# Row sums, index queries and index keys of the first pass moved inside it; first x chunk in four transfers, first weights split by two engines

### What does this kernel compute?

```python
h = rms_norm(x, norm_g)
(aq, ak, av, az, iq, ik, iw, pu, pz, gq, gk, gv, gg, gz) = split_columns(h @ w_in)
# A: per query, keys chosen by an indexer: 4 heads x 64, shared key, top 256
s = relu(einsum('bqhd,bsd->bqhs', iq, ik))
score = where(causal, einsum('bqhs,bqh->bqs', s, iw), -inf)
_, idx = top_k(score, 256)            # then softmax attention, 6 heads x 64, QK-norm
# B: causal pooling over windows 2, 4, 8, 16, minus identity, then a linear map
# C: gated linear attention, 4 heads, d_k 48, d_v 96, per-head output RMSNorm
y = concat([ya * silu(az), yb * silu(pz), yc * silu(gz)]) @ w_out
return x + y
```

### What was edited?

The first chunk of x comes in four transfers of 128 x 256 and is rounded piece by piece; w_a's first chunk is loaded ahead of it and split by ScalarE and VectorE in place of GpSimd; norm_g is loaded from ScalarE's queue. The row sums go from the last k of the first pass (bank 0) to the one before it (bank 7), and GpSimd makes rstd in the middle of its weight splits. The last k takes in the index queries, the first half of the key transposes and the query transposes. All index dot products come before `shared_tile(0)`, by halves. The square sums of the last four key tiles are squared in one ScalarE instruction and reduced in one VectorE instruction at search step 2; the scaled gated-attention tiles and the normed query are made before the mask; `turn_keys` is one slot later.

```diff
-NORMS_IN = {1: (0, 1), 2: (2, 3), 4: (4, 5), 6: (6, 7)}
-NORM_AT = (4, 5, 7, 8, 12, 13, 16, 17)
+FIRST = 4
+PIECES = [(0, n * S // FIRST, (n + 1) * S // FIRST) for n in range(FIRST)]
+PIECES += [(k, 512 * half, 512 * half + 512) for k in range(1, K) for half in range(2)]
+NORMS_IN = {1: (0, 1), 2: (2, 3), 3: (4, 5), 5: (6, 7)}
+SUM_AT = 2
+NORM_AT = (5, 6, 8, 9, 12, 13, 16, 17)
...
-WARM = 6
+WARM = 5
...
+        def pieces(i):
+            return FIRST // 2 * (i + 1) if i < 2 else FIRST + i - 1
...
+                if i == RAW:
+                    sp.wait_ge(w0_split, 1)
+                elif i > RAW:
+                    sp.wait_ge(w_ready, i - RAW)
...
-            sp.dma_start(norm_g[:, :], d["norm_g"]).then_inc(first_in, 16)
-            for k in range(K):
+            load_w(0)
+            for n, (_, first, end) in enumerate(PIECES[:FIRST]):
+                sp.dma_start(x_raw[:, first // 512, first % 512:first % 512 + end - first],
+                             d["xT"][0:P, first:end]).then_inc(first_x[n], 16)
+            for k in range(1, K):
                 load_w(k)
                 for half in range(2):
                     i = 2 * k + half
                     if i >= 8:
-                        sp.wait_ge(hT_ready, i - 7)
+                        sp.wait_ge(hT_ready, pieces(i - 8))
                         sp.wait_ge(x_squared, i - 7)
                     sp.dma_start(x_raw[:, i % 8, :], d["xT"][k * P:(k + 1) * P, 512 * half:512 * half + 512]).then_inc(xT_in[i % 8], 16)
             sp.dma_start(w_iq[:, :, :], d["w_iq"]).then_inc(iq_in, 16)
-            for i in range(K, 2 * K):
+            for i in range(K, K + 3):
                 load_w(i)
             for name, dst in (("const", const[:, :]), ("qgain", qgain[:, :]), ("kgain", kgain[:, :]), ("gain_o", gain_o[:, :]),
                               ("w_gate", wg[GP:GP + RANK, :]), ("b_gate", wg[GP + RANK:GP + RANK + 1, :]),
                               ("valid", valid[:, :])):
                 sp.dma_start(dst, d[name]).then_inc(const_in, 16)
+            for i in range(K + 3, 2 * K):
+                load_w(i)
...
+            def index_queries():
+                pe.wait_ge(a_kept, 1)
+                pe.wait_ge(wiq_split, 1)
+                for k in range(K):
+                    last = three(bank[0][:, 0:IH * IDIM], hT_hi[:, k, tiles(OWN)], hT_lo[:, k, tiles(OWN)], wiq_hi[:, k, :],
+                                 wiq_lo[:, k, :], k == 0, k == K - 1)
+                last.then_inc(iq_made, 1)
+            def turn_index_keys(half):
+                pe.wait_ge(const_in, SMALL)
+                pe.wait_ge(a_kept, 4 * half + 4)
+                for i in range(4):
+                    last = nc.tensor.transpose(bank[2 + half][0:IGW, tiles(i)], a_tok[:, 4 * half + i, 0:IGW], ident)
+                last.then_inc(ikgT_made, 1)
+            def turn_index_queries():
+                pe.wait_ge(iq_kept, 1)
+                pe.wait_ge(a_kept, 2)
+                for h in range(IH):
+                    last = nc.tensor.transpose(bank[1][0:IDIM, tiles(h)], iq_tok[:, h * IDIM:(h + 1) * IDIM], ident)
+                last.then_inc(iqT_made, 1)
             for k in range(K):
-                pe.wait_ge(w_ready, k + 1)
+                if k == 0:
+                    pe.wait_ge(w0_split, 1)
+                else:
+                    pe.wait_ge(w_ready, k)
                 for t in range(T):
-                    if t % 4 == 0:
-                        pe.wait_ge(hT_ready, 2 * k + t // 4 + 1)
+                    if k == K - 2 and t == T - 1:
+                        pe.wait_ge(ms_ready, 1)
+                    if k == 0 and t % 2 == 0:
+                        pe.wait_ge(hT_ready, t // 2 + 1)
+                    elif t % 4 == 0:
+                        pe.wait_ge(hT_ready, pieces(2 * k + t // 4))
                     last = three(bank[t][:, 0:WA], hT_hi[:, k, tiles(t)], hT_lo[:, k, tiles(t)], wa_hi[:, k, :], wa_lo[:, k, :],
                                  k == 0, k == K - 1)
                     if k == K - 1:
                         last.then_inc(a_made, 1)
-                    if k == K - 1 and t == 0:
+                    if k == K - 2 and t == T // 2 - 1:
                         pe.wait_ge(sq_added, 2 * K)
                         for u in range(T):
-                            last = mm(bank[0][:, SSC + u:SSC + u + 1], sq_sum[:, tiles(u)], ones[:, :], start=False, stop=(u == T - 1),
+                            last = mm(bank[T - 1][:, SSC + u:SSC + u + 1], sq_sum[:, tiles(u)], ones[:, :], start=False, stop=(u == T - 1),
                                       skip_group_check=True)
                         last.then_inc(ss_made, 1)
-            pe.wait_ge(a_kept, 1)
-            pe.wait_ge(wiq_split, 1)
-            for k in range(K):
-                last = three(bank[0][:, 0:IH * IDIM], hT_hi[:, k, tiles(OWN)], hT_lo[:, k, tiles(OWN)], wiq_hi[:, k, :], wiq_lo[:, k, :],
-                             k == 0, k == K - 1)
-            last.then_inc(iq_made, 1)
-            pe.wait_ge(const_in, SMALL)
-            for t in range(T):
-                pe.wait_ge(a_kept, max(t + 1, 4))
-                last = nc.tensor.transpose(bank[2 + t // 4][0:IGW, tiles(t % 4)], a_tok[:, t, 0:IGW], ident)
-                if t % 4 == 3:
-                    last.then_inc(ikgT_made, 1)
-            pe.wait_ge(iq_kept, 1)
-            pe.wait_ge(a_kept, T)
-            for h in range(IH):
-                last = nc.tensor.transpose(bank[4][0:IDIM, tiles(h)], iq_tok[:, h * IDIM:(h + 1) * IDIM], ident)
-            last.then_inc(iqT_made, 1)
+                    if k == K - 1 and t == T // 2 - 1:
+                        index_queries()
+                        turn_index_keys(0)
+                    if k == K - 1 and t == T - 3:
+                        turn_index_queries()
+            turn_index_keys(1)
...
-            def dots(h):
+            def dots(h, half):
                 pe.wait_ge(iq_split, 1)
-                pe.wait_ge(ik_split, 2)
+                pe.wait_ge(ik_split, half + 1)
                 if h >= 2:
                     pe.wait_ge(dots_relu, h - 1)
-                for half in range(2):
-                    cols = slice(512 * half, 512 * half + 512)
-                    last = three(bank[(6, 4)[h % 2] + half], iq_hi[0:IDIM, h, :], iq_lo[0:IDIM, h, :], ik_hi[0:IDIM, cols],
-                                 ik_lo[0:IDIM, cols], True, True)
-                last.then_inc(dots_made, 1)
-            shared_tile(0, 0, K - 2)
-            dots(0)
-            dots(1)
-            shared_tile(0, K - 2, K)
-            dots(2)
-            pe.wait_ge(gg_kept, 2)
-            own_chunk(0)
-            dots(3)
-            own_chunk(1)
+                cols = slice(512 * half, 512 * half + 512)
+                last = three(bank[(6, 4)[h % 2] + half], iq_hi[0:IDIM, h, :], iq_lo[0:IDIM, h, :], ik_hi[0:IDIM, cols],
+                             ik_lo[0:IDIM, cols], True, True)
+                if half == 1:
+                    last.then_inc(dots_made, 1)
+            for half in range(2):
+                dots(0, half)
+                dots(1, half)
+            for h in range(2, IH):
+                dots(h, 0)
+                dots(h, 1)
+            shared_tile(0)
             for s in range(SLOTS):
                 if s == 1:
                     shared_tile(s, 0, 2)
-                    own_chunk(OWN_FIRST[s])
+                    pe.wait_ge(gg_kept, 2)
+                    for m in range(OWN_FIRST[s] + 1):
+                        own_chunk(m)
                     gate_logits(0)
...
-                if 5 <= s <= 10:
-                    turn_keys(s - 5)
+                if 6 <= s <= 11:
+                    turn_keys(s - 6)
...
+            act.dma_start(norm_g[:, :], d["norm_g"]).then_inc(first_in, 16)
             run(rsum[:, 0:1], nc.const_aps.tensor(0.0, [P, 1]), ACT.Copy)
+            act.wait_ge(w_in[0], 16)
+            run(wa_hi[:, 0, :], raw[:, 0, 0:WA], ACT.Copy).then_inc(w0_rounded, 1)
             act.wait_ge(first_in, 16)
+            for n, (_, first, end) in enumerate(PIECES[:FIRST]):
+                act.wait_ge(first_x[n], 16)
+                run(hT_hi[:, 0, first:end], flat(x_raw[:, 0:2, :])[:, first:end], ACT.Copy, scale=norm_g[:, 0:1]).then_inc(hi_ready, 1)
...
+            def round_index_keys(half):
+                act.wait_ge(ikgT_made, half + 1)
+                run(ik_hi[0:IDIM, 512 * half:512 * half + 512], bank[2 + half][0:IDIM, :], ACT.Copy).then_inc(ik_rounded, 1)
+            act.wait_ge(rstd_ready, 1)
+            for t in range(T // 2):
+                keep_first(t)
             act.wait_ge(iq_made, 1)
             run(iq_tok[:, :], bank[0][:, 0:IH * IDIM], ACT.Copy, scale=r_own).then_inc(iq_kept, 1)
-            for half in range(2):
-                act.wait_ge(ikgT_made, half + 1)
-                run(ik_hi[0:IDIM, 512 * half:512 * half + 512], bank[2 + half][0:IDIM, :], ACT.Copy).then_inc(ik_rounded, 1)
```

(170 more changed lines are left out.)

### What does the profiler show before the change?

How to read it: one execution, slowest core, us unless ns; L and a number is a source line. 1 busy time by engine, 2 the same in 40 slices (tenths; PEclk the granted TensorE clock), 3 DMA queues, 4 the chain that set the end, 5 groups by cost and what they waited for, 6 DMA issues and landing times.

```text
span 240.6 us, 3768 instructions; the slowest of 8 cores (234.5 to 240.6 us)
## 1 busy us (share of the span) xinstructions
PE 225.4 (94%) x1325; PEld 199.4 (83%) x1325; DVE 181.9 (76%) x331; ACT 123.2 (51%) x233; POOL 174.5 (73%) x161
## 2 busy tenths in 40 slices
PE   7699999999999999999899999953999999999994
PEld 6488888999689899999789989943788888999773
DVE  0499996249999999999999999999459895551122
ACT  2665583054566776536583749960525464522210
POOL 1589559879986996999997877899999998000020
PEclk9889999999999999999999999996559999999999
DMA  5999823853543354232334532661783996011002
GB/s 110 278 319 236 263 76 77 143 153 90 131 114 94 104 147 103 80 96 78 103 105 157 143 98 68 109 216 31 233 204 107 256 264 221 0 33 57 0 0 87
DMA packets 16899, 31.18 MB, mean 130 GB/s; under 512 B 2401, under 2 KB 9074, under 8 KB 16626
## 3 DMA queue, kind: packets, MB, share of 16 engines
q1 hardware_dynamic: 16882, 30.96, 46.8%
HBM read 30.43 MB, written 0.52 MB: 129 GB/s over the span
## 4 chain that ended last, share of the span: by engine, by line
DVE 48%; PE 43%; issue 4%; DMA 2%; ACT 1%; SPq 0%; DVEq 0%; ACTq 0%
DVE relus L1068 17%; PE ps L382 9%; PE ps L383 8%; PE ps L384 8%; PE ps L675 5%; PE ps L654 4%; DVE a_tok L1075 3%; DVE cand L1088 3%; DVE ksq L1029 3%; DVE scores L1058 2%; DVE xu_lo L1141 2%; PE ps L718 2%; PE ps L644 2%; PE ps L677 2%; DMA x_raw<-in_xT 2%
## 5 line engine op out<-in xcount | busy, mean ns | idle before, releaser
L1252 POOL TENSOR_TENSOR own_lo<-raw,own_hi 128x384 fp32r<-128x384 f32 (+2 forms) x40 | 52.8, 1335 | 11.7 <-ACT own_hi L795 11.3
L1068 DVE TENSOR_SCALAR_CACHE_REDUCE relus<-scores,cand 128x1024 uint8<-128x1024 f32 x32 | 40.6, 1269 | 0.0
L795 ACT ACTIVATE own_hi<-raw 128x384 fp32r<-128x384 f32 (+2 forms) x40 | 22.9, 579 | 14.0 <-PE ps L384 8.0
L675 PE MATMUL ps<-kd,xu_hi 128*128 128x384 f32 x56 | 21.2, 429 | 6.5 <-DVE xu_lo L1141 6.3
L382 PE MATMUL ps<-wa_hi,hT_hi 128*128 128x468 f32 x64 | 24.7, 385 | 1.9 <-DVE hT_lo L1012 1.9
L383 PE MATMUL ps<-wa_lo,hT_hi 128*128 128x468 f32 x64 | 24.8, 387 | 0.0
L384 PE MATMUL ps<-wa_hi,hT_lo 128*128 128x468 f32 x64 | 24.6, 384 | 0.0
L1141 DVE SCALAR_TENSOR_TENSOR xu_lo<-xu_raw,rstd,xu_hi 128x512 fp32r<-128x512 f32 x14 | 18.9, 1357 | 5.7 <-ACT xu_hi L846 5.7
L1012 DVE SCALAR_TENSOR_TENSOR hT_lo<-x_raw,norm_g,hT_hi 128x512 fp32r<-128x512 f32 x16 | 15.0, 936 | 8.3 <-ACT hT_hi L764 8.3
L1361 POOL TENSOR_TENSOR wo_lo<-wo_raw,wo_hi 128x1024 fp32r<-128x1024 f32 x8 | 20.4, 2545 | 0.7
L382 PE MATMUL ps<-wg_hi,hT_hi 128*128 128x288 f32 x64 | 19.3, 301 | 0.3 <-PE ps L384 0.2
(11 more groups left out here) (240 smaller groups left out, 675.1 us busy)
## 6 DMA issues: line engine op xcount, KB each, us to landing
x_raw<-in_xT SPq DMA_DIRECT2D x16, 256.0 KB, 5.5
raw<-in_w_own SPq DMA_DIRECT2D x16, 256.0 KB, 2.7
wo_raw<-in_w_out SPq DMA_DIRECT2D x8, 512.0 KB, 5.4
xu_raw<-in_x SPq DMA_DIRECT2D x14, 256.0 KB, 5.6
raw<-in_w_a SPq DMA_DIRECT2D x8, 234.0 KB, 4.8
raw<-in_w_own SPq DMA_DIRECT2D x8, 224.0 KB, 2.7
raw<-in_w_own SPq DMA_DIRECT2D x8, 192.0 KB, 2.5
raw<-in_w_gv SPq DMA_DIRECT2D x8, 192.0 KB, 2.5
```

Source lines behind the costliest of these rows:

```text
L675: mm(bank[c][:, 0:2 * GKW], xu_hi[:, i % 2, tiles(c)], flat(kd[:, t, :, :]), start=first, stop=final, skip_group_check=True)
L795: run(own_hi[m % RING][:, 0:own_width(m)], raw[:, i % RAW, 0:own_width(m)], ACT.Copy).then_inc(own_rounded, 1)
L1068: link(vec.tensor_scalar(out=seen[:, 0:S], in0=scores[:, :], scalar1=threshold, scalar2=None, op0=op, op1=ALU.add, accum_out=cnt[:, :]))
L1252: gp.tensor_tensor(own_lo[m % RING][:, 0:width], raw[:, (NSHARED + m) % RAW, 0:width], own_hi[m % RING][:, 0:width].bitcast(F32), ALU.subt ...
```

### How fast was the old version?

| | |
|---|---|
| median, lowest, highest of 3 runs | 247.4, 243.3, 257.63 us |
| the profiled execution: time, span of the slowest core (core 5) | 242.32 us, 240.6 us |
| spans of cores 0 to 7 | 234.7, 239.3, 240.6, 240.0, 234.5, 240.6, 234.9, 237.9 us |
| granted TensorE clock of cores 0 to 7 | 0.971, 0.957, 0.957, 0.956, 0.978, 0.936, 0.971, 0.964 |
| busy on core 5: PE, DVE, POOL, ACT | 225.4 (94%), 181.9 (76%), 174.5 (73%), 123.2 (51%) us |

### What happened to the run time?

The edit cost 1.9% of the run time.

The changed kernel is slower: 1.019 times the kernel before, interval 1.013 to 1.026. Its lowest times are 248.06 and 248.55 us (the latter is the profiled execution, span 246.8 us) against 243.3 to 244 us of the kernel before. Its median of 4 runs, 255.59 us (before 245.64), holds two of 262.6 and 262.8 us in which two cores had a lower clock; the ratio leaves such runs out.

What follows compares the result with a forecast made beforehand. It took TensorE's products and VectorE's search with the decayed keys, meeting at about 163 to 168 us, as the bound; from 242.3 us, gains of 1 less 1, 5, and 1 us or so gave 236.5 us, range 229 to 245.

Steps and rivals of the forecast that it cites:

- the search begins 4 to 8 us earlier: VectorE's search after the index dot products: expected to begin 4 to 8 us earlier because the change starts it earlier.
- the late key sums: Key sums inside VectorE's search: expected to pay back 2 us of its earlier beginning.
- The four relus of the dot products: Before the search on core 5: from 60.7 to 71.8 us before, expected back to back from about 57 to 62.
- the start: TensorE's first product, at 8.38 us before, should come 1 us earlier.
- the row sums: Last tile of the seventh k: waits for their eviction behind VectorE's 2.6 us index-weight subtraction, a loss of about 1 us.
- 5 of the 6 us wait before the last stage: TensorE's wait for VectorE at about 163 to 168 us, some 6 us on core 1: 5 us expected to go.
- the clock: TensorE's half clock after that wait: 1 us or so gained, as TensorE becomes the bound; a short wait may still halve it.
- The stated way to slower: Waits between chained dot products and for row sums halve every core's clock for 20 us: 246 us; slower 0.10.

### Why was the prediction wrong?

The forecast was 236.5 us, range 229 to 245, faster with a chance of 0.64. Measured was a kernel 1.9% slower, at 248 us.

**The main cause.** VectorE runs its instructions in the order written. The change put the scaled tiles and the normed query ahead of the mask, and the second decay round behind the transposed query. The first made VectorE wait 9.0 to 9.5 us on every core, on the slowest from the end of the search (134.2 us) until GpSimd had cleared the padded tiles (143.6 us), with 11 us of mask work ready. The second put a wait of 4.8 to 8.1 us in its place once the first was undone. With both orders put back the kernel took 237.25 us, 0.968 of the kernel before; with both edits made in the kernel before, and nothing else of the change, it took 1.019 of its time. So the two orders cost 5% in the changed kernel and 1.9% in the one before, and the slowdown of 1.9% is what is left of 5% behind a gain of 3%. By the Trainium skill, "DVE: scalar operands, raw-bit mode, write accounting and state across instructions", section "5. Flops that outlive an instruction", VectorE's queue is one in-order queue; the trace agrees, a 9.5 us hole with ready work behind it.

**Right: the search begins 4 to 8 us earlier.** It began at 65.5 to 68.2 us in place of 73.0 to 76.4, 5.0 to 10.0 us earlier core by core (more than 8 on two of them), and paid 1.9 us for the late key sums, forecast as 2. The four relus of the dot products were expected back to back from 57 to 62 us; on the slowest core they ran from 58.6 to 66.3 us, with waits of 1.1 and 1.9 us for TensorE between them.

**Mis-sized, and not what failed: the start and the row sums.** 1 us was forecast at the start and 3.0 us came (first product at 5.35 us in place of 8.39 on the same core; 1.7 to 3.2 us over the cores), of which 1.5 us went again in a wait for the second x chunk at 12.7 us. The 1 us wait of the seventh k for the row sums' eviction did not come; the trace of waits has none.

**Wrong: "5 of the 6 us wait before the last stage" go.** This is the step that failed. That wait grew to 8.3 to 9.7 us, on all eight cores. The forecast moved the search and let all of VectorE's work behind it move along. It gave the reordered blocks no term, and so did not ask when their inputs are there. The trace of before had the answer: the pads were cleared at 134 to 141 us, by a slot of TensorE's work and not by the search, and the same change moved that clearing one slot later, while the search, which had ended at 138 to 141 us, was to end some 2 to 6 us earlier (4 to 8 less the 2 for the key sums). With that clearing alone put back a slot earlier, the wait for it was 1.6 to 2.1 us and the kernel took 1.002 of the time before.

**Also wrong in the sum: whose wait it was.** The 5 us came from a core that had waited 6 us, and were taken off the time of the whole kernel. Four cores had such a wait. Core 5, as slow as any with 240.6 us, waited 1.3 us, so it could gain little there; and the terms as written make 6 us, thus 236.3 us.

**Wrong by the same step: the clock.** 1 us was to be gained. The wait of 9.7 us on the slowest core was followed by a clock of 0.50 from 170 to past 185 us. With both orders put back the wait was at most 1.1 us and the clock stayed 1.00 there. That a short wait may still bring the half clock was said rightly: it came behind 1.3 us on core 5 of the kernel before, and behind 2.1 and 2.2 us on two cores of the kernel in which both orders and the slots were put back. Of the 13.3 us between the two spans, 6.6 are the earlier start of the stage, and the rest agrees with 15 us at half the clock (about 7 us of work, an estimate from those two rows).

**The stated way to slower was the wrong one.** It was the half clock from 60 us on, with 246 us. That clock did come, on all cores (0.50 to 0.63 from 60 to 66 us), though for 7 to 10 us and not the 20 that were feared, and the time was near 246 us; but the kernel at 237.25 us has the same half clock in the same place (0.52). The number agreed for another reason. What the half clock itself costs was not tried.

### What carries over to other kernels?

Before moving a block forward in an engine's order, look up in the trace when its last input arrives, and from which engine's pace; a block is safe where it stands if everything behind it waits for the same input anyway. When one path is made earlier, inputs that were early by accident (here pads cleared at 134 to 141 us for a search ending at 138 to 141) become the late ones. When two reorderings lie in series, undo them together before judging either: one alone gave 1.5%, the other alone nothing that can be seen, both 5%.

### What did the runs show of the hardware?

A cast of 128x192 on VectorE took 2.41 us in the changed kernel (core 3), side by side with a subtraction of 128x1024 on GpSimd that ended at 162.8 us:

```profile
160.48 2.41 DVE L1195 CAST kd<-ed 128x192 fp32r<-128x192 f32 x1
160.40 2.37 POOL L1407 TENSOR_TENSOR kT_lo<-kT,kT_hi 128x1024 fp32r<-128x1024 f32 x1 [0.18 <-POOL gate L1401]
```

The same cast took 0.26 us in the kernel with both orders put back (core 7), at a moment when GpSimd ran nothing (154.1 to 156.1 us):

```profile
154.22 0.35 DVE L1194 TENSOR_TENSOR ed<-ed,gk 128x192 f32<-128x192 f32 x1
154.60 0.26 DVE L1195 CAST kd<-ed 128x192 fp32r<-128x192 f32 x1
154.89 0.36 DVE L1196 TENSOR_TENSOR kd<-ed,kd 128x192 fp32r<-128x192 f32 x1
```

By the Trainium skill, "SBUF — State Buffer", section "SBUF: two separate sides", VectorE (in a 2-port mode, or with two SBUF inputs) and GpSimd share a pair of ports that one instruction holds to its end while the other blocks; the ends at 162.8 and 162.9 us agree with that, though no run shows in which mode the cast ran.

This is worth more than one cast. The twelve decay instructions of VectorE took 6.0 to 7.0 us together on every core of the kernel with both orders put back, where they were done by 158.2 us, ahead of GpSimd's subtraction. They took 7.3 to 11.7 us in the changed kernel, where they ran until 166 to 171 us beside it, and 11.3 us on core 1 of the kernel before, one of those that waited 6 us. So VectorE's lateness before the last stage is in part this: work that is delayed meets GpSimd's and grows. No run moved GpSimd's subtraction alone, so its share of the 5% is not separated.
